# Summing the eight head masks of a PEER gate tile on VectorE, before a single transpose, instead of in PSUM by eight transposes

## The chip, the cores and the metric

The kernel runs on the 8 cores of one Trainium2 chip, each with its own tokens and with no exchange between cores. The metric is the device time of the slowest core in microseconds (us), lower is better. TensorE is called PE, its weight loads PEld, VectorE DVE, ScalarE ACT, GpSimd POOL.

## What is computed

One layer of a decoder trunk. The part that matters here is the PEER block, a mixture over 16384 single-neuron experts with 8 heads. The reference, cut to it:

```
sc = einsum('thpk,pnk->thpn', q, sub_keys)        # per head: 128 + 128 key scores
v1, i1 = top_k(sc[:, :, 0], 16); v2, i2 = top_k(sc[:, :, 1], 16)
cand = v1[..., :, None] + v2[..., None, :]        # expert score = sum of two key scores
top, pos = top_k(cand, 16)
g = softmax(top)
act = gelu(einsum('td,thkd->thk', xb, expert_u[eidx])) * g
out = einsum('thk,thkd->td', act, expert_v[eidx])
```

The kernel gathers nothing. It works through all experts densely: for each token and each head an expert's gate is exp(score - shift) where the score is at or above the head's threshold (the middle between the 16th and 17th best score), and zero elsewhere. The eight heads' gates are added, multiplied by gelu of the expert's activation, and go against the expert's output row.

## The kernel before

Each core has 1152 tokens (1024 of a prompt, 128 samples): `NTILE` = 9 tiles of 128. After the projections and the top-k stage, which sets threshold and shift of each token and head (`thb`), comes the loop over experts: 32 groups (`NGRP`) of 4 chunks (`GCH`) of 128 experts. One group has three stages, one behind the other on PE's queue:

- Stage A (L857, L859): for each of the 4 chunks 128 rows of `pu` are transposed (L321, copied out by ACT L326 and DVE L329) and multiplied with the tokens, 3 blocks of 384 tokens by 16 matmuls. ACT applies gelu and writes `AT` (experts on partitions, tokens along the free axis).
- Gate stage (L886 to L894): for each of 9 token tiles and 8 heads, which makes 72 steps, two matmuls of 512 columns (L886, L889) put the scores of 128 tokens for 512 experts into a PSUM bank (tokens on partitions); four banks rotate. ACT writes exp of it to `Eb` (L892), DVE compares the scores with the threshold and multiplies by `Eb` into `Gb`, bf16 (L894). Both rotate over four buffers. The gate has tokens on partitions and `AT` has experts there, so four 128x128 matmuls against the identity (L869, in `issue_gt`) transpose each head's `Gb`. They accumulate in PSUM over the heads, so that the sum over heads costs no further instruction. Behind head 7, DVE multiplies the sum into `AT` (L874). A list (`LAG` = 3) issues the transposes of a head three heads later than its scores.
- Stage O (L906, L913): 48 blocks of 4 matmuls of `Vb` with `AT`, and one DVE addition into `PT` for each block.

A small class `Sched` puts each instruction on its engine's queue in the order in which the code is written, and adds a semaphore wait for each tile that is read or overwritten. Only PE leaves out waits on itself; DVE waits on its own semaphore where it reads what it wrote. All four `Vb` loads of the next group wait for stage O, and the third `Ustg` load stands behind them on POOL's queue.

Of the kernel before, what the change touches and what calls it, by code (L numbers as in the profile page):

```python
# [7 lines left out]
BF16 = mybir.dt.bfloat16  # L8
AF = mybir.ActivationFunctionType
ALU = mybir.AluOpType  # L10
# [10 lines left out]
GCH = 4  # L21
# [135 lines left out]
def build_program(dbg=False, upto=99):  # L157
# [57 lines left out]
    V = lambda fn, r=(), w=(): S.op("vector", fn, r, w)  # L215
    A = lambda fn, r=(), w=(): S.op("scalar", fn, r, w)
    G = lambda fn, r=(), w=(): S.op("gpsimd", fn, r, w)
    T = lambda fn, r=(), w=(): S.op("tensor", fn, r, w)
# [5 lines left out]
    with gst:  # L224
        def gsb(name, shape, dt):
# [9 lines left out]
        ident_b = gsb("ident_b", [128, 128], BF16)  # L235
# [11 lines left out]
          r=["ident_f"], w=["ident_f"])  # L247
# [5 lines left out]
        with tst:  # L253
# [15 lines left out]
            for c in range(8):  # L269
                p, pn = pa.next()  # L270
                T(lambda e, p=p, c=c: e.transpose(out=p[:, 0:13], in_=chv_tm[0:13, c * 128:(c + 1) * 128],
                                                  identity=ident_f[0:13, 0:13]),
                  r=["chv_tm", "ident_f"], w=[pn])
# [4 lines left out]
              r=["chv"], w=["chv"])  # L278
            V(lambda e: e.tensor_scalar(out=chv[:, :, 13], in0=chv[:, :, 13], scalar1=-8.0, scalar2=None, op0=ALU.mult),
              r=["chv"], w=["chv"])  # L280
            V(lambda e: e.memset(BDa[:], 0.0), w=["BDa"])
            V(lambda e: e.memset(BDx[:], 0.0), w=["BDx"])
            for c in range(8):
                for hh in range(2):
                    DMA(BDa[hh * 64:(hh + 1) * 64, c, hh * 64:(hh + 1) * 64], lru_wa[2 * c + hh], "BDa",
                        r=[], w=["BDa"], eng="gpsimd")
# [5 lines left out]
            for p_ in range(2):  # L292
                p, pn = pa.next()
# [406 lines left out]
        if upto >= 2:  # L700
            est = ExitStack()
            with est:
                def esb(name, shape, dt):
                    return est.enter_context(nc.sbuf_tensor(uq(name), list(shape), dt))
# [99 lines left out]
                if upto >= 3:  # L804
# [10 lines left out]
                    Vb = esb("Vb", [128, GCH, DM], BF16)  # L815
                    AT = esb("AT", [128, GCH, NTOK], BF16)
                    Ebuf = Rot([(esb("Eb%d" % i, [128, 512], BF16), "Eb%d" % i) for i in range(4)])
                    Gbuf = Rot([(esb("Gb%d" % i, [128, 512], BF16), "Gb%d" % i) for i in range(4)])
                    Kx1 = Rot([(esb("Kx1_%d" % i, [128, GCH, 128], BF16), "Kx1_%d" % i) for i in range(2)])
                    Kx2 = esb("Kx2", [128, GCH, 128], BF16)  # L820
                    V(lambda e: e.tensor_copy(out=Kx2[:], in_=KT[:, 1, :].unsqueeze(1).to_broadcast([128, GCH, 128])), r=["KT"], w=["Kx2"])
# [17 lines left out]
                    for grp in range(NGRP):  # L839
# [7 lines left out]
                        for cc in range(GCH):  # L847
# [6 lines left out]
                            for tt in range(3):  # L854
                                p, pn = psS
                                for dc in range(16):
# [1 line left out]
                                                                                   start=(dc == 0), stop=(dc == 15)), r=[utn, "h2T"], w=[pn])  # L858
                                A(lambda e, p=p, cc=cc, tt=tt: e.activation(out=AT[:, cc, tt * TT:(tt + 1) * TT], in_=p[:, 0:TT],  # L859
                                                                            func=AF.Gelu_apprx_tanh), r=[pn], w=["AT"])  # L860
                        LAG = 3
                        pgs = {}

                        def issue_gt(i, h, gbf, gbn):
                            if h == 0:
                                pgs[i] = psG.next()
                            pg, pgn = pgs[i]
                            for cc in range(GCH):
                                T(lambda e, pg=pg, gbf=gbf, cc=cc, h=h: e.matmul(  # L869
                                    pg[:, cc * 128:(cc + 1) * 128], lhsT=gbf[:, cc * 128:(cc + 1) * 128], rhs=ident_b[:],  # L870
                                    start=(h == 0 and cc == 0), stop=(h == 7 and cc == GCH - 1), skip_group_check=True),
                                  r=[gbn, "ident_b"], w=[pgn])
                            if h == 7:
                                V(lambda e, pg=pg, i=i: e.tensor_tensor(out=AT[:, :, i * 128:(i + 1) * 128],  # L874
                                                                        in0=pg[:].rearrange("p (c t) -> p c t", t=128),
                                                                        in1=AT[:, :, i * 128:(i + 1) * 128], op=ALU.mult),
                                  r=[pgn, "AT"], w=["AT"])

                        pend = []
                        for i in range(NTILE):  # L880
                            for h in range(8):
                                idx = i * 8 + h
                                pd, pdn = psD.next()
                                eb, ebn = Ebuf.next()
                                gbf, gbn = Gbuf.next()
                                T(lambda e, pd=pd, h=h, i=i, k1=k1: e.matmul(pd[:], lhsT=qT[:, 2 * h, i * 128:(i + 1) * 128],  # L886
                                                                             rhs=k1[:].rearrange("p a b -> p (a b)"), start=True, stop=False),
                                  r=["qT", k1n], w=[pdn])
                                T(lambda e, pd=pd, h=h, i=i: e.matmul(pd[:], lhsT=qT[:, 2 * h + 1, i * 128:(i + 1) * 128],  # L889
                                                                      rhs=Kx2[:].rearrange("p a b -> p (a b)"), start=False, stop=True),  # L890
                                  r=["qT", "Kx2"], w=[pdn])
                                A(lambda e, pd=pd, eb=eb, idx=idx: e.activation(out=eb[:], in_=pd[:], func=AF.Exp, bias=thb[:, 1, idx:idx + 1]),  # L892
                                  r=[pdn, "thb"], w=[ebn])
                                V(lambda e, pd=pd, eb=eb, gbf=gbf, idx=idx: e.scalar_tensor_tensor(  # L894
                                    out=gbf[:], in0=pd[:], scalar=thb[:, 0, idx:idx + 1], in1=eb[:], op0=ALU.is_ge, op1=ALU.mult),
                                  r=[pdn, "thb", ebn], w=[gbn])
                                pend.append((i, h, gbf, gbn))
                                if len(pend) > LAG:
                                    issue_gt(*pend.pop(0))
                        while pend:  # L900
                            issue_gt(*pend.pop(0))
                        for dc in range(16):
                            for tt in range(3):
                                po, pon = psO.next()
# [120 lines left out]
```

How the kernel before makes its waits and increments, by code:

```python
            def body(engobj):  # L130
                for (fn, waits, inc) in per_eng[eng_name]:
                    for s, v in waits.items():
                        engobj.wait_ge(sems[s], v)
                    ins = fn(engobj)
                    ins.then_inc(sems[inc[0]], inc[1])
                if eng_name == "sync":
                    for (s, v) in final:
                        engobj.wait_ge(sems[s], v)
```

## Time and profile before

| | us |
|---|---|
| two runs: median (lowest, highest) | 7516.64 (7512.82, 7520.46) |
| the profiled execution: its own time | 7523.59 |
| its span, slowest core (core 4) | 7522.1 |
| spans of the eight cores | 7436.5 to 7522.1 |
| busy in the span: PE, DVE, ACT, POOL | 5279.4, 3745.9, 2378.3, 429.9 |

The page profiles one execution on the slowest core. A group of instructions has a line of the kernel, an engine and an operation, what is written and read, and how often; then the busy time, the mean duration of one in ns, and the engine's idle time in front of them with what ended it. Where consecutive instructions overlap, their durations sum to more than the time that they take; the distance from start to start is then the pace. PEclk is the granted TensorE clock as a share of 2.4 GHz.

### The profile page before, as it was taken

Reading aid. Unit: us, or ns where it says so; the run is one execution under the profiler, and the core shown is the slowest. Engines: PE = TensorE matmul, PEld = TensorE weight load, DVE = VectorE, ACT = ScalarE, POOL = GpSimd, SP = SyncE. Lnnn points to the kernel's source line nnn. Section 1 sums busy time; section 2 is a strip of 40 time slices with the busy share of each in tenths; the row PEclk is TensorE's granted clock in tenths of the full one; section 3 lists DMA queues with packets and bytes.
Section 4 is the critical chain, followed back from the end, with each engine's and each line's share of the span. In section 5 each row is a group of like instructions: output and inputs, shape, how many; then the busy total and the mean of one; then the engine's idle time right before and its main releaser. Section 6 shows DMA issues by size and latency. Waiting matters only on the chain.

```text
span 7522.1 us, 108697 instructions; the slowest of 8 cores (7436.5 to 7522.1 us)
## 1 busy us (share of the span) xinstructions
PE 5279.4 (70%) x33771; PEld 2633.1 (35%) x33771; DVE 3745.9 (50%) x6722; ACT 2378.3 (32%) x3526; POOL 429.9 (6%) x596
## 2 busy tenths in 40 slices
PE   5144466545720188888888888888888888888882
PEld 1112233212310044444444444444444444444441
DVE  0432334111069856545654665465456545654664
ACT  0243420001100044334433443353344334433431
POOL 2201000102200000000000000000000000000000
PEclk9566688777865599999999999999999999999995
DMA  7236244756610111121112112111211121111103
GB/s 122 84 34 65 33 53 71 136 93 124 97 16 0 26 26 24 24 46 24 24 28 41 24 24 42 28 24 24 43 26 24 23 46 24 24 36 33 24 18 117
DMA packets 264396, 336.51 MB, mean 45 GB/s; under 512 B 177728, under 2 KB 186184, under 8 KB 257050
## 3 DMA queue, kind: packets, MB, share of 16 engines
q0 software_dynamic: 240448, 235.18, 20.6%
q1 hardware_dynamic: 23392, 94.38, 4.2%
q8 instruction: 293, 4.80, 0.3%
q14 instruction: 263, 2.15, 0.1%
HBM read 533.83 MB, written 30.83 MB: 75 GB/s over the span
## 4 chain that ended last, share of the span: by engine, by line
PE 55%; DMA 14%; DVE 14%; issue 9%; ACT 6%; POOL 1%; DVEq 0%; SPq 0%; ACTq 0%; POOLq 0%
PE pf L906 14%; PE pf L857 11%; PE pf L869 7%; DMA Ustg<-pu 6%; PE pf L886 5%; PE pf L889 5%; PE pf L446 4%; DVE Gb L894 4%; DMA xr<-xm 3%; DMA wada<-w_ada 3%; PE pb L321 2%; PE pf L718 2%; PE pf L361 2%; DVE PT L913 1%; ACT AT L859 1%
## 5 line engine op out<-in xcount | busy, mean ns | idle before, releaser
L894 DVE SCALAR_TENSOR_TENSOR Gb<-pf,thb,Eb 128x512 bf16<-128x512 f32 x2304 | 1574.3, 743 | 396.3 <-ACT Eb L892 367.8
L892 ACT ACTIVATE Eb<-pf,thb 128x512 bf16<-128x512 f32 x2304 | 1506.5, 687 | 234.2 <-PE pf L869 171.4
L906 PE MATMUL pf<-AT,Vb 128*128 128x384 bf16 x6144 | 1219.3, 328 | 105.9 <-DVE PT L913 34.2
L857 PE MATMUL pf<-h2T,UT 128*128 128x384 bf16 x6144 | 1119.7, 338 | 236.6 <-ACT AT L859 236.6
L913 DVE TENSOR_TENSOR PT<-pf,PT 128x384 f32<-128x384 f32 x1488 | 829.5, 557 | 452.3 <-PE pf L906 414.9
L869 PE MATMUL pf<-ident_b,Gb 128*128 128x128 bf16 x9216 | 892.3, 219 | 213.1 <-DVE Gb L894 206.4
L869 PEld LDWEIGHTS pf<-ident_b,Gb 128*128 128x128 bf16 x9216 | 564.9, 97 | 990.7 <-issue 983.3
L889 PE MATMUL pf<-Kx,qT 128*128 128x512 bf16 x2304 | 882.2, 383 | 0.0
L886 PE MATMUL pf<-Kx,qT 128*128 128x512 bf16 x2304 | 881.7, 383 | 0.0
L857 PEld LDWEIGHTS pf<-h2T,UT 128*128 128x128 bf16 x6144 | 595.5, 101 | 719.2 <-issue 389.5
L906 PEld LDWEIGHTS pf<-AT,Vb 128*128 128x128 bf16 x6144 | 502.2, 97 | 816.1 <-issue 614.2
L329 DVE COPY UT<-pb 128x1024 bf16<-128x1024 bf16 x128 | 88.5, 691 | 1186.4 <-PE pf L857 879.2
L326 ACT ACTIVATE UT<-pb 128x1024 bf16<-128x1024 bf16 x128 | 131.0, 1023 | 1461.9 <-PE pb L321 1461.7
L859 ACT ACTIVATE AT<-pf 128x384 bf16<-128x384 f32 x384 | 188.2, 490 | 1042.6 <-PE pf L857 847.9
L361 PE MATMUL pf<-wada,cT 128*128 128x512 bf16 x768 | 233.8, 457 | 199.7 <-DMA wada<-w_ada 132.8
L446 PE MATMUL pf<-hT,win 128*128 128x512 bf16 (+1 forms) x1920 | 319.1, 328 | 10.4 <-DMA win<-w_in 10.4
L321 PE MATMUL pb<-ident_b,Ustg 128*128 128x128 bf16 x2048 | 152.4, 234 | 208.7 <-DMA Ustg<-pu 208.0
L221 POOL DMA_DIRECT2D Vb<-pv x128 | 67.7, 530 | 3673.4 <-PE pb L321 3668.3
L744 PE MATMUL pf<-KT,qT 128*128 128x128 bf16 x144 | 17.0, 282 | 359.4 <-ACT scs L749 358.3
L321 PE MATMUL pb<-ident_b,hb 128*128 128x128 bf16 x448 | 52.2, 309 | 281.7 <-DVE stats L395 234.7
L889 PEld LDWEIGHTS pf<-Kx,qT 128*128 128x128 bf16 x2304 | 227.2, 99 | 13.4
L886 PEld LDWEIGHTS pf<-Kx,qT 128*128 128x128 bf16 x2304 | 226.2, 98 | 14.3
(191 smaller groups left out, 3573.3 us busy)
## 6 DMA issues: line engine op xcount, KB each, us to landing
Ustg<-pu POOLq DMA_DIRECT2D x128, 512.0 KB, 9.6
Vb<-pv POOLq DMA_DIRECT2D x128, 512.0 KB, 8.8
wada<-w_ada POOLq DMA_DIRECT2D x192, 256.0 KB, 6.5
win<-w_in POOLq DMA_DIRECT2D x64, 512.0 KB, 7.3
xt<-xm SPq DMA_DIRECT2D x9, 1024.0 KB, 4.9
pre_d<-PRE SPq DMA_DIRECT2D x16, 576.0 KB, 2.8
xr<-xm SPq DMA_DIRECT2D x36, 256.0 KB, 5.4
x_d<-xr SPq DMA_DIRECT2D x36, 256.0 KB, 3.8
```

The costliest lines, as they stand in the source:

```text
L321: T(lambda e, p=p, j=j, dc=dc: e.transpose(out=p[:, j * 128:(j + 1) * 128], in_=src_bf[:, dc * 128:(dc + 1) * 128], identity=ident_b[:]), ...
L361: T(lambda e, p=p, g=g, nb=nb, kc=kc, wb=wb: e.matmul(p[:], lhsT=cT[:, g, kc, :], rhs=wb[:, nb * 512:(nb + 1) * 512], start=(kc == 0), sto ...
L446: T(lambda e, p=p, kc=kc: e.matmul(p[:, 0:n], lhsT=wb[:, kc, :], rhs=srcT[:, kc, c0:c0 + n], start=(kc == 0), stop=(kc == 15)), r=[wn, src ...
L857: T(lambda e, p=p, dc=dc, tt=tt, ut=ut: e.matmul(p[:, 0:TT], lhsT=ut[:, dc, :], rhs=h2T[:, dc, tt * TT:(tt + 1) * TT], start=(dc == 0), st ...
L859: A(lambda e, p=p, cc=cc, tt=tt: e.activation(out=AT[:, cc, tt * TT:(tt + 1) * TT], in_=p[:, 0:TT], func=AF.Gelu_apprx_tanh), r=[pn], w=[" ...
L869: T(lambda e, pg=pg, gbf=gbf, cc=cc, h=h: e.matmul(pg[:, cc * 128:(cc + 1) * 128], lhsT=gbf[:, cc * 128:(cc + 1) * 128], rhs=ident_b[:], s ...
L886: T(lambda e, pd=pd, h=h, i=i, k1=k1: e.matmul(pd[:], lhsT=qT[:, 2 * h, i * 128:(i + 1) * 128], rhs=k1[:].rearrange("p a b -> p (a b)"), s ...
L889: T(lambda e, pd=pd, h=h, i=i: e.matmul(pd[:], lhsT=qT[:, 2 * h + 1, i * 128:(i + 1) * 128], rhs=Kx2[:].rearrange("p a b -> p (a b)"), sta ...
L892: A(lambda e, pd=pd, eb=eb, idx=idx: e.activation(out=eb[:], in_=pd[:], func=AF.Exp, bias=thb[:, 1, idx:idx + 1]), r=[pdn, "thb"], w=[ebn])
L894: V(lambda e, pd=pd, eb=eb, gbf=gbf, idx=idx: e.scalar_tensor_tensor(out=gbf[:], in0=pd[:], scalar=thb[:, 0, idx:idx + 1], in1=eb[:], op0= ...
L906: T(lambda e, po=po, cc=cc, dc=dc, tt=tt: e.matmul(po[:, 0:TT], lhsT=Vb[:, cc, dc * 128:(dc + 1) * 128], rhs=AT[:, cc, tt * TT:(tt + 1) * TT],
L913: V(lambda e, po=po, dc=dc, tt=tt: e.tensor_tensor(out=PT[:, dc, tt * TT:(tt + 1) * TT], in0=po[:, 0:TT], in1=PT[:, dc, tt * TT:(tt + 1) * ...
```

## The change

The sum over heads moves from PSUM to SBUF. Head 0 of a tile writes its gate into a new accumulator `Ga` (two of them, used in turn, bf16, in place of the fourth `Gb`). Heads 1 to 7 write `Gb` (three buffers) as before, and a DVE addition `Ga` = `Ga` + `Gb`, all bf16 in SBUF, follows for each, issued one head late; the last of a tile comes directly behind the one for head 6. Only the finished sum is transposed: 4 matmuls for a tile instead of 32, and they stand behind the scores of head 3 of the next tile (for the last tile, behind everything). The multiplication into `AT` follows them as before. The stages A and O are as they were.

```diff
-                        LAG = 3
-                        pgs = {}
-                        def issue_gt(i, h, gbf, gbn):
-                            if h == 0:
-                                pgs[i] = psG.next()
-                            pg, pgn = pgs[i]
...
-                                    start=(h == 0 and cc == 0), stop=(h == 7 and cc == GCH - 1), skip_group_check=True),
-                                  r=[gbn, "ident_b"], w=[pgn])
-                            if h == 7:
+                        def issue_gt(i, ga, gan):
+                            pg, pgn = psG.next()
...
+                                    pg[:, cc * 128:(cc + 1) * 128], lhsT=ga[:, cc * 128:(cc + 1) * 128], rhs=ident_b[:],
+                                    start=True, stop=True), r=[gan, "ident_b"], w=[pgn])
...
+                                if h == 0:
+                                    V(lambda e, pd=pd, eb=eb, ga=ga, idx=idx: e.scalar_tensor_tensor(
+                                        out=ga[:], in0=pd[:], scalar=thb[:, 0, idx:idx + 1], in1=eb[:], op0=ALU.is_ge, op1=ALU.mult),
+                                      r=[pdn, "thb", ebn], w=[gan])
+                                else:
+                                    gbf, gbn = Gbuf.next()
...
+                                    if pend_add is not None:
+                                        pb_, pbn_ = pend_add
+                                        V(lambda e, ga=ga, pb_=pb_: e.tensor_tensor(out=ga[:], in0=ga[:], in1=pb_[:], op=ALU.add),
+                                          r=[gan, pbn_], w=[gan])
+                                    pend_add = (gbf, gbn)
+                                if h == 3 and pend_gt is not None:
+                                    issue_gt(*pend_gt)
+                                    pend_gt = None
+                            pb_, pbn_ = pend_add
+                            V(lambda e, ga=ga, pb_=pb_: e.tensor_tensor(out=ga[:], in0=ga[:], in1=pb_[:], op=ALU.add),
+                              r=[gan, pbn_], w=[gan])
+                            pend_gt = (i, ga, gan)
+                        issue_gt(*pend_gt)
```

On DVE, one tile in the middle of the gate stage before (the numbers behind the names tell the buffers apart):

```order
L874 TENSOR_TENSOR AT<-pf,AT 128x4x128
L894 SCALAR_TENSOR_TENSOR Gb_116<-pf,thb,Eb_112 128x512
L894 SCALAR_TENSOR_TENSOR Gb_113<-pf,thb,Eb_109 128x512
L894 SCALAR_TENSOR_TENSOR Gb_114<-pf,thb,Eb_110 128x512
L894 SCALAR_TENSOR_TENSOR Gb_115<-pf,thb,Eb_111 128x512
```

And a tile of DVE's queue in the changed kernel, from the additions for heads 4 and 5 of a tile to head 3 of the next:

```order
L900 TENSOR_TENSOR Ga_117<-Ga_117,Gb_115 128x512
L895 SCALAR_TENSOR_TENSOR Gb_114<-pf,thb,Eb_112 128x512
L900 TENSOR_TENSOR Ga_117<-Ga_117,Gb_113 128x512
L907 TENSOR_TENSOR Ga_117<-Ga_117,Gb_114 128x512
L890 SCALAR_TENSOR_TENSOR Ga_116<-pf,thb,Eb_109 128x512
L895 SCALAR_TENSOR_TENSOR Gb_115<-pf,thb,Eb_110 128x512
L895 SCALAR_TENSOR_TENSOR Gb_113<-pf,thb,Eb_111 128x512
L900 TENSOR_TENSOR Ga_116<-Ga_116,Gb_115 128x512
L895 SCALAR_TENSOR_TENSOR Gb_114<-pf,thb,Eb_112 128x512
L900 TENSOR_TENSOR Ga_116<-Ga_116,Gb_113 128x512
L868 TENSOR_TENSOR AT<-pf,AT 128x4x128
L895 SCALAR_TENSOR_TENSOR Gb_115<-pf,thb,Eb_109 128x512
```

The eight mask instructions of a tile and its one multiplication remain, and seven additions have come between them. Two additions, those for heads 6 and 7, stand side by side and share `Ga`; the others have a mask instruction between them.

On PE, the end of a group's gate stage and the first row of stage O, before:

```order
L886 MATMUL pf<-Kx_0_117,qT 128x512
L889 MATMUL pf<-Kx_119,qT 128x512
L869 MATMUL pf<-ident_b,Gb_116 128x128 x4
L886 MATMUL pf<-Kx_0_117,qT 128x512
L889 MATMUL pf<-Kx_119,qT 128x512
L869 MATMUL pf<-ident_b,Gb_113 128x128 x4
L869 MATMUL pf<-ident_b,Gb_114 128x128 x4
L869 MATMUL pf<-ident_b,Gb_115 128x128 x4
L869 MATMUL pf<-ident_b,Gb_116 128x128 x4
L906 MATMUL pf<-AT,Vb 128x384 x192
```

The same place in the changed kernel:

```order
L865 MATMUL pf<-ident_b,Ga_117 128x128 x4
L881 MATMUL pf<-Kx_0_118,qT 128x512
L884 MATMUL pf<-Kx_120,qT 128x512
L881 MATMUL pf<-Kx_0_118,qT 128x512
L884 MATMUL pf<-Kx_120,qT 128x512
L881 MATMUL pf<-Kx_0_118,qT 128x512
L884 MATMUL pf<-Kx_120,qT 128x512
L881 MATMUL pf<-Kx_0_118,qT 128x512
L884 MATMUL pf<-Kx_120,qT 128x512
L865 MATMUL pf<-ident_b,Ga_116 128x128 x4
L915 MATMUL pf<-AT,Vb 128x384 x192
```

Between the last tile's scores and stage O, PE has four transposes left instead of sixteen, and they wait for the last addition.

## Rows read from the trace of the kernel before

**Rows 1.** Part 4 of the page: the chain that ended last, by engine.

```profile
PE 55%; DMA 14%; DVE 14%; issue 9%; ACT 6%; POOL 1%; DVEq 0%; SPq 0%; ACTq 0%; POOLq 0%
```

**Rows 2.** Busy time by stage of one group: A, gate, O.

```profile
core 4: us, PE busy (x) PEld busy (x) DVE busy (x) ACT busy (x) POOL busy (x), PEclk, DMA share, GB/s
3497.00:3542.50 45.50, 34.87 (x229) 20.38 (x227) 2.07 (x3) 9.70 (x15) 1.75 (x4) 0.96 0.46 90
3542.50:3602.80 60.30, 52.30 (x435) 26.66 (x433) 54.03 (x81) 49.10 (x74) 0.00 (x0) 0.97 0.01 2
3602.80:3644.90 42.10, 39.81 (x218) 17.41 (x219) 27.70 (x50) 1.02 (x1) 2.09 (x4) 1.00 0.02 3
```

**Rows 3.** Part 5 of the page: the groups of the gate stage.

```profile
L894 DVE SCALAR_TENSOR_TENSOR Gb<-pf,thb,Eb 128x512 bf16<-128x512 f32 x2304 | 1574.3, 743 | 396.3 <-ACT Eb L892 367.8
L892 ACT ACTIVATE Eb<-pf,thb 128x512 bf16<-128x512 f32 x2304 | 1506.5, 687 | 234.2 <-PE pf L869 171.4
L869 PE MATMUL pf<-ident_b,Gb 128*128 128x128 bf16 x9216 | 892.3, 219 | 213.1 <-DVE Gb L894 206.4
```

**Rows 4.** Timeline in a gate stage: start us, us, engine, line, what.

```profile
3545.67 1.41 DVE L894 SCALAR_TENSOR_TENSOR Gb<-pf,thb,Eb 128x512 bf16<-128x512 f32 x2 [10.92 <-ACT Eb L892]
...
3563.19 0.38 PE L886 MATMUL pf<-Kx,qT 128*128 128x512 bf16 x1
...
3563.41 0.38 PE L889 MATMUL pf<-Kx,qT 128*128 128x512 bf16 x1
...
3563.63 0.38 PE L869 MATMUL pf<-ident_b,Gb 128*128 128x128 bf16 x4
...
3563.85 0.38 PE L886 MATMUL pf<-Kx,qT 128*128 128x512 bf16 x1
...
3566.90 0.68 DVE L874 TENSOR_TENSOR AT<-pf,AT 128x512 bf16<-128x512 f32 x1
...
3567.50 5.42 DVE L894 SCALAR_TENSOR_TENSOR Gb<-pf,thb,Eb 128x512 bf16<-128x512 f32 x8
...
3572.84 0.68 DVE L874 TENSOR_TENSOR AT<-pf,AT 128x512 bf16<-128x512 f32 x1
```

**Rows 5.** L894 in the first, seventh and last group (instructions, first and last start).

```profile
L894 DVE SCALAR_TENSOR_TENSOR Gb<-pf,thb,Eb x72: 739/740/752, 2654.3 to 2707.5; 128x512 bf16<-128x512 f32 x72
L894 DVE SCALAR_TENSOR_TENSOR Gb<-pf,thb,Eb x72: 739/740/751, 3545.7 to 3600.4; 128x512 bf16<-128x512 f32 x72
L894 DVE SCALAR_TENSOR_TENSOR Gb<-pf,thb,Eb x72: 739/741/752, 7253.8 to 7306.6; 128x512 bf16<-128x512 f32 x72
```

**Rows 6.** DVE groups that bound the price of the addition.

```profile
L671 DVE TENSOR_TENSOR xr<-xr,wtmp 128x512 f32<-128x512 f32 x36 | 24.9, 692 | 199.2 <-DMA xr<-xm 199.0 <-DVE wtmp L668 0.2
L913 DVE TENSOR_TENSOR PT<-pf,PT 128x384 f32<-128x384 f32 x1488 | 829.5, 557 | 452.3 <-PE pf L906 414.9 <-DVE PT L913 27.1 <-PE pb L321 7.9
L329 DVE COPY UT<-pb 128x1024 bf16<-128x1024 bf16 x128 | 88.5, 691 | 1186.4 <-PE pf L857 879.2 <-ACT UT L326 307.2
L841 DVE COPY Kx<-KT 128x512 bf16<-128x512 bf16 x32 | 13.3, 416 | 0.0
```

**Rows 7.** DVE timeline in the top-k stage: a chain of instructions that wait on DVE itself.

```profile
2298.46 4.96 DVE L768 TENSOR_TENSOR cand<-vtop 128x4608 f32<-128x4608 f32 x1
2303.52 2.74 DVE L776 MAX8 ctop<-cand 128x8 f32<-128x576 f32 x4
...
2308.42 0.74 DVE L778 MATCH_REPLACE8 wk<-ctop,cand 128x576 f32<-128x576 f32 x1
2309.08 2.73 DVE L781 MAX8 ctop<-wk 128x8 f32<-128x576 f32 x4
```

**Rows 8.** The clock: 2 us of a gate stage (columns of rows 2), then PE behind a load.

```profile
3548.00:3550.00 2.00, 2.00 (x12) 1.16 (x11) 1.61 (x3) 1.01 (x3) 0.00 (x0) 0.50 0.00 0
...
3510.73 4.02 PE L857 MATMUL pf<-h2T,UT 128*128 128x384 bf16 x16
...
3519.03 2.76 PE L857 MATMUL pf<-h2T,UT 128*128 128x384 bf16 x16 [0.79 <-ACT AT L859]
```

More of the change, by code:

```diff
@@ L817, in build_program @@
                     Ebuf = Rot([(esb("Eb%d" % i, [128, 512], BF16), "Eb%d" % i) for i in range(4)])
-                    Gbuf = Rot([(esb("Gb%d" % i, [128, 512], BF16), "Gb%d" % i) for i in range(4)])
+                    Gbuf = Rot([(esb("Gb%d" % i, [128, 512], BF16), "Gb%d" % i) for i in range(3)])
+                    Gacc = Rot([(esb("Ga%d" % i, [128, 512], BF16), "Ga%d" % i) for i in range(2)])
                     Kx1 = Rot([(esb("Kx1_%d" % i, [128, GCH, 128], BF16), "Kx1_%d" % i) for i in range(2)])
@@ L860, in build_program @@
                                                                             func=AF.Gelu_apprx_tanh), r=[pn], w=["AT"])
-                        LAG = 3
-                        pgs = {}
-                        def issue_gt(i, h, gbf, gbn):
-                            if h == 0:
-                                pgs[i] = psG.next()
-                            pg, pgn = pgs[i]
-                            for cc in range(GCH):
-                                T(lambda e, pg=pg, gbf=gbf, cc=cc, h=h: e.matmul(
-                                    pg[:, cc * 128:(cc + 1) * 128], lhsT=gbf[:, cc * 128:(cc + 1) * 128], rhs=ident_b[:],
-                                    start=(h == 0 and cc == 0), stop=(h == 7 and cc == GCH - 1), skip_group_check=True),
-                                  r=[gbn, "ident_b"], w=[pgn])
-                            if h == 7:
[L874 to L879, printed above, removed]
+                        def issue_gt(i, ga, gan):
+                            pg, pgn = psG.next()
+                            for cc in range(GCH):
+                                T(lambda e, pg=pg, ga=ga, cc=cc: e.matmul(
+                                    pg[:, cc * 128:(cc + 1) * 128], lhsT=ga[:, cc * 128:(cc + 1) * 128], rhs=ident_b[:],
+                                    start=True, stop=True), r=[gan, "ident_b"], w=[pgn])
+                            V(lambda e, pg=pg, i=i: e.tensor_tensor(out=AT[:, :, i * 128:(i + 1) * 128],
+                                                                    in0=pg[:].rearrange("p (c t) -> p c t", t=128),
+                                                                    in1=AT[:, :, i * 128:(i + 1) * 128], op=ALU.mult),
+                              r=[pgn, "AT"], w=["AT"])
+                        pend_gt = None
                         for i in range(NTILE):
+                            ga, gan = Gacc.next()
+                            pend_add = None
                             for h in range(8):
@@ L884, in build_program @@
                                 eb, ebn = Ebuf.next()
-                                gbf, gbn = Gbuf.next()
                                 T(lambda e, pd=pd, h=h, i=i, k1=k1: e.matmul(pd[:], lhsT=qT[:, 2 * h, i * 128:(i + 1) * 128],
@@ L893, in build_program @@
                                   r=[pdn, "thb"], w=[ebn])
[L894 to L901, printed above, removed]
+                                if h == 0:
[4 more added lines that the diff above has]
+                                    gbf, gbn = Gbuf.next()
+                                    V(lambda e, pd=pd, eb=eb, gbf=gbf, idx=idx: e.scalar_tensor_tensor(
+                                        out=gbf[:], in0=pd[:], scalar=thb[:, 0, idx:idx + 1], in1=eb[:], op0=ALU.is_ge, op1=ALU.mult),
+                                      r=[pdn, "thb", ebn], w=[gbn])
+                                    if pend_add is not None:
[5 more added lines that the diff above has]
+                                    issue_gt(*pend_gt)
+                                    pend_gt = None
+                            pb_, pbn_ = pend_add
[3 more added lines that the diff above has]
+                        issue_gt(*pend_gt)
                         for dc in range(16):
```

## The prediction

> **What bounds the kernel now.** I read the chain that ended last first, then the stages of one group, then single tiles. The chain is 55% PE and only 14% DVE [rows 1], and by itself that speaks for a change that takes matmuls away from PE. The stages say more. A group takes about 148 us: roughly 45 in stage A, 60 in the gate stage and 42 in stage O [rows 2]. In A and O DVE has air (2.07 us busy of 45.5, 27.7 of 42.1). In the gate stage it is busy for 54.0 of 60.3 us, and most of what is left lies before its first instruction.
>
> The pace inside the stage is the distance between starts. On DVE, the multiplications into `AT` of two tiles start at 3566.90 and 3572.84, so a tile takes 5.94 us; in between, eight mask instructions start 0.60 us behind the first of them and run for 5.42 us. That is (5.42 - 0.74) / 7 = 0.67 us for a head, though one lasts 743 ns: a DVE instruction starts some 0.08 us before its predecessor's record ends. On PE a head takes from 3563.19 to 3563.85, 0.66 us: two score matmuls of 0.22 us each and 0.22 us for four transposes [rows 4]. ACT's instruction lasts 687 ns [rows 3]. So three engines go side by side at 0.66 to 0.67 us a head, and DVE has the multiplication (0.60 us) on top.
>
> Is DVE's 0.66 its own, or is it held by PE? The first two masks of the stage tell: PE is several heads ahead, and 1.41 us for two still means starts 1.41 - 0.75 = 0.66 apart [rows 4]. It is DVE's own pace. So the tile is set by DVE: 8 x 0.66 + 0.60 = 5.88 us, of 5.94 measured. PE needs 8 x 0.66 = 5.28.
>
> **The change part by part.**
>
> Removed: 28 of 32 transposes of a tile, 28 x 0.055 = 1.5 us of PE (0.22 us for four [rows 4]), 14 us for a group and 444 us for the 32 groups. It is worth nothing on the path as long as DVE sets the pace, which it does more than before.
>
> Added: 7 additions for a tile, 63 for a group, 2016 in all, with bf16 in and out, in SBUF. The trace has no such instruction, so I bound it. The same operation in f32 on 512 elements takes 692 ns, on 384 elements 557 ns [rows 6]: 135 ns for 128 elements, 1.05 ns each, and a fixed part of 692 - 540 = 152 ns. That the addition takes 692 ns is the upper end. DVE copies 1024 bf16 elements from PSUM in 691 ns, as long as 512 f32 ones [rows 6], so it can take bf16 at two a cycle; then the addition is 152 + 270 = 422 ns. The nearest row agrees: the bf16 copy of 512 elements at 416 ns [rows 6], though it has one source. The lower end is four elements a cycle, 152 + 135 = 287 ns. I take 422, and on the queue 422 - 80 = 0.34 us (ends 0.61 and 0.21).
>
> The Trainium skill has a rule for this in "VectorE: DVE Perf Modes", section "The perf-mode tier table": a tensor_tensor on bf16 in SBUF runs at two elements a cycle and never at four, and any PSUM operand puts it at one. No row here has such an instruction; its PSUM side fits the 0.68 us of the multiplication into `AT` [rows 4]. By its 1224 ns for 2048 elements, an estimate for 512 would be about 424 ns, and the sum below would stay.
>
> Waits: each addition waits on DVE's own semaphore, since it reads `Ga`. Six of seven depend on instructions at least two back. In the top-k stage an instruction that waits in this way (MAX8 behind the fourth MATCH_REPLACE8, which reads what the first wrote) starts at 2309.08, while its predecessor ends at 2309.16: the overlap stays. One that needs its direct predecessor starts at 2303.52 against 2303.42: a gap of 0.10 us [rows 7]. So the seventh addition, directly behind the sixth, costs 0.08 + 0.10 = 0.18 us more, nine times a group: 1.6 us. Queued behind it is the next tile's first mask, whose `Eb` has long been there, so that it only shifts.
>
> Gained: DVE's own small waits in the stage. The first to the last mask takes 53.2, 54.7 and 52.8 us in three groups, 53.6 on the average [rows 5]; DVE's own work would be 71 x 0.66 + 8 x 0.60 = 51.7 us. The 1.9 us between are waits for PE and ACT, part of them while the clock is at half [rows 8]. With 1.0 us of DVE work a head and four score banks ahead, I count them as gone. PE needs 0.43 us a head, at half clock 0.86; ACT 0.69. Neither can hold DVE. A new tile takes 5.28 + 0.60 + 7 x 0.34 + 0.18 = 8.4 us. The transposes moved behind head 3 find `Ga` ready: the fifth head's scores, queued behind them, need a bank that only a later mask frees.
>
> The end of the stage: the last addition must end before four transposes can start (0.08 us, no overlap), and these run at half clock perhaps (another 0.2): 0.3 us.
>
> The clock behind the gate stage. PE, 98% full before, has 16 x 0.22 + 0.22 = 3.7 us of work in 8.4 us, and at the end it stands still while DVE works through the four heads that were ahead, some 4 us, and again behind the short transposes. In this trace the clock fell to half in the gate stage soon after PE's wait for the first masks (0.50 in the window [rows 8]). Restarts also begin at half clock: the first 16 matmuls behind a wait took 4.02 us, where 16 take 2.76 later on [rows 8]. I charge stage O with one such start, 1.3 us. The bounds are 0 (the clock holds) and 2 us (PE was fully bound for the 4 us).
>
> The Trainium skill, "TensorE: Matmul & The Clock Gate", section "Why this matters for your kernels", warns against idle gaps of PE above about 3 us between bursts, which put it back to half rate. The slow start at 3510.73, behind the wait for a load at the head of the group, fits it [rows 8]. By that rule the term of 1.3 us is due in each group, and without it the time would be 42 us lower.
>
> The sum for a group: 63 x 0.34 = 21.4, and 1.6, less 1.9, and 0.3, and 1.3: 22.7 us. Times 32 groups: +726 us. Stages A and O keep their instructions, DMAs and queues (POOL has no work in the gate stage [rows 2]), so that nothing is charged there. The profiled execution took 7523.59 us, so 8250 us; the runs' median is 7 us lower, so I say 8243 us, 9.7% above it.
>
> **The rivals.**
>
> B: every addition pays for its wait. If the semaphore costs 0.18 us at each of the other six too, 6 x 0.18 x 288 tiles = 311 us more: 8554. Against it stands the overlap kept in rows 7. 5%.
>
> C: additions at one element a cycle, 0.61 us: 2016 x 0.27 = 544 us more: 8787. For it: the operation shares L671's form, and every tensor_tensor in the trace is f32 somewhere and at that rate. Against it: the copies in rows 6. 8%.
>
> D: a smaller fixed part. 0.25 us on the queue is between my value and the lower end (0.21, which would give 7981): 2016 x 0.09 = 181 us less: 8062. The Trainium skill, "VectorE: DVE Perf Modes", section "The TRN2 errata", has a cycle table with 58 fixed cycles, from which 327 ns would be an estimate for this addition, and notes itself that measured fixed parts are about 150 cycles. Its 58 is contradicted by the 152 ns of rows 6. 6%.
>
> E, the other side, not slower: the masks are held by PE's stream after all, and without the transposes mask plus addition fit in ACT's step of 687 ns. Then a tile takes 8 x 0.687 = 5.5 us instead of 5.94, 9 x 32 x 0.44 = 127 us less: 7397. It decides from the point where the added work of a tile falls under about 0.65 us with the other terms (0.09 us an addition; 150 us over the kernel), which is below the fixed part of any row. For it speaks the PE share of the chain [rows 1]; against it the first two masks of the stage [rows 4]. 2%.
>
> **How the numbers follow.** A, the sum above, has 79%; its own range is 8130 to 8360 (the addition 0.04 us either way is 80 us, the clock term 0 to 2 us is 64 at most). The range for 8 in 10 adds D below and half of the way to B above: 8060 to 8480, leaving out C, B, E and the tails. The ends of the addition's price (7981, 8787) lie outside it, as the rows stand closer to the middle value. A measurement of this kernel can tell about 2% from no change. A to D are all slower by over 7%: slower 0.97, within 2% 0.02, faster 0.01.
>
> **What would show it.** The new addition group: x2016, near 422 ns (327, 692: D, C). DVE timeline: two multiplications into `AT` start 8.4 us apart, with an addition starting 0.66 us behind a mask and the next mask 0.34 behind it; in B 0.10 us gaps before each. DVE in the gate stage has no idle beyond the start and one wait at the end; the first to the last mask takes 73 to 75 us. Transposes: x1152. The granted clock in the gate stage below 0.9 and the first matmuls of stage O at half. I am wrong if DVE waits for ACT or PE within the stage, if the additions are not about 0.34 us apart from their neighbours, or if stages A and O change by more than 2 us a group.

## The result, and the profile after

The changed kernel takes 8271.06 us (median of 11 runs) beside 7561.62 us (10 runs) for the kernel before on the same chips: ratio 1.0968, 95% interval 1.0909 to 1.1026, slower. The prediction was 8243 us, from 7516.6 us, which is a ratio of 1.097. The profiled execution took 8193.72 us (7523.59 before). In some runs of every kernel here, the unchanged one too, the cores of a die or of both had a lower granted clock and the time was up to 6% longer; the ratios (not the medians) leave out the runs in which that is plain, so that a ratio is not the quotient of two medians, and differences under 1% are read below from the stages of a group, not from whole times.

The chain that ended last, by engine, from the page of the changed kernel:

```profile
PE 45%; DVE 20%; DMA 13%; issue 13%; ACT 8%; POOL 1%; DVEq 0%; SPq 0%; ACTq 0%; POOLq 0%
```

PE gave ten points of its share [rows 1], and DVE, ACT and issue took them. Busy time by stage of one group, in the order A, gate, O, for the changed kernel (columns as in rows 2):

```profile
3420.00:3467.70 47.70, 35.82 (x231) 21.02 (x229) 2.09 (x4) 9.71 (x15) 2.06 (x4) 0.93 0.46 87
3467.70:3547.90 80.20, 49.30 (x183) 12.15 (x180) 74.95 (x144) 50.10 (x74) 0.00 (x0) 0.91 0.00 1
3547.90:3589.00 41.10, 38.54 (x196) 16.36 (x197) 26.19 (x47) 0.00 (x0) 0.00 (x0) 0.96 0.00 1
```

The gate stage went from 60.3 us [rows 2] to 80.2 us, and DVE is busy for 75.0 of them. PE's matmul count there fell from 435 to 183, and its share fell. The other two stages hardly moved. The groups of DVE in the changed kernel:

```profile
L895 DVE SCALAR_TENSOR_TENSOR Gb<-pf,thb,Eb 128x512 bf16<-128x512 f32 x2016 | 1470.8, 741 | 0.1
L900 DVE TENSOR_TENSOR Ga<-Ga,Gb 128x512 bf16<-128x512 bf16 x1728 | 711.3, 412 | 0.0
L890 DVE SCALAR_TENSOR_TENSOR Ga<-pf,thb,Eb 128x512 bf16<-128x512 f32 x288 | 214.6, 745 | 361.1 <-ACT Eb L887 360.3
L907 DVE TENSOR_TENSOR Ga<-Ga,Gb 128x512 bf16<-128x512 bf16 x288 | 122.5, 425 | 30.1
```

An addition lasts 412 ns. L895 has 0.1 us of idle in front of it in the whole kernel, L900 none: within the stage DVE waits for no other engine. The 30.1 us in front of L907, the second of two additions side by side, are 0.10 us of idle at each of its 288 places. DVE's timeline of one tile in the changed kernel:

```profile
3481.99 0.68 DVE L868 TENSOR_TENSOR AT<-pf,AT 128x512 bf16<-128x512 f32 x1
...
3485.57 0.74 DVE L895 SCALAR_TENSOR_TENSOR Gb<-pf,thb,Eb 128x512 bf16<-128x512 f32 x1
3486.23 0.41 DVE L900 TENSOR_TENSOR Ga<-Ga,Gb 128x512 bf16<-128x512 bf16 x1
3486.74 0.43 DVE L907 TENSOR_TENSOR Ga<-Ga,Gb 128x512 bf16<-128x512 bf16 x1
3487.27 0.75 DVE L890 SCALAR_TENSOR_TENSOR Ga<-pf,thb,Eb 128x512 bf16<-128x512 f32 x1
...
3489.25 0.41 DVE L900 TENSOR_TENSOR Ga<-Ga,Gb 128x512 bf16<-128x512 bf16 x1
3489.58 0.74 DVE L895 SCALAR_TENSOR_TENSOR Gb<-pf,thb,Eb 128x512 bf16<-128x512 f32 x1
...
3490.58 0.68 DVE L868 TENSOR_TENSOR AT<-pf,AT 128x512 bf16<-128x512 f32 x1
```

From 3489.25 to 3489.58 is the pace of an addition, 0.33 us; the one in front of L907 takes 0.51 us. From one multiplication into `AT` to the next are 8.59 us here, 8.40 us in the tile behind it (3490.58 to 3498.98), where 5.94 stood before [rows 4]. The 0.19 us between the two lie in front of L890, which starts 0.53 us behind L907 at 64 such places of 2048, this one among them, and 0.34 us behind it at the others.

A group falls into four parts, which the start times of instructions bound. The table gives their means over the 32 groups and the eight cores of one profiled execution: the gate stage from its first to its last mask, its end from there to the first matmul of stage O, stage O from its first to its last matmul, and the rest to the next first mask, which is mostly stage A.

| us in a group | gate | end | stage O | A and start |
|---|---|---|---|---|
| before | 53.76 | 2.33 | 40.13 | 52.32 |
| changed | 73.57 | 3.40 | 41.07 | 52.22 |
| changed, second run (a1) | 73.58 | 3.39 | 41.08 | 52.57 |
| e1, additions left out | 52.68 | 1.67 | 41.11 | 52.63 |
| e2, additions beside all transposes | 73.67 | 2.50 | 40.91 | 52.47 |
| e3, accumulator in f32 | 91.99 | 3.93 | 41.72 | 53.00 |
| e5, last addition one mask later | 71.96 | 3.38 | 41.59 | 52.92 |
| e6, additions on POOL | 79.62 | 5.55 | 41.33 | 52.77 |
| e10, spare matmuls before stage O | 73.59 | 3.19 | 40.56 | 52.84 |
| e4, before with one load moved | 53.46 | 2.33 | 39.81 | 47.74 |
| e7, changed with that load moved | 73.60 | 3.41 | 41.10 | 47.35 |
| e8, e4 with two banks in stage A | 53.58 | 2.34 | 39.83 | 38.03 |

The change adds 19.8 + 1.1 + 0.9 - 0.1 = 21.7 us to a group, 695 us to 32 of them.

### The profile page after: what moved, and what is told of

Same layout as the page of the kernel before. It is cut to its first block, busy times and chain, and to the rows that moved or that the text cites. A ratio compares the mean times of both kernels' runs of the same rounds, so it can differ in the third digit from the quotient of the medians.

```text
span 8192.2 us, 94567 instructions; the slowest of 8 cores (8137.0 to 8192.2 us)
## 1 busy us (share of the span) xinstructions
PE 5238.5 (64%) x25707; PEld 2213.9 (27%) x25707; DVE 4412.1 (54%) x8738; ACT 2413.3 (29%) x3526; POOL 431.2 (5%) x596
## 4 chain that ended last, share of the span: by engine, by line
PE 45%; DVE 20%; DMA 13%; issue 13%; ACT 8%; POOL 1%; DVEq 0%; SPq 0%; ACTq 0%; POOLq 0%
PE pf L915 14%; PE pf L858 10%; PE pf L881 6%; DVE Gb L895 6%; DMA Ustg<-pu 5%; DVE Ga L900 4%; PE pf L446 4%; PE pf L884 4%; DMA wada<-w_ada 3%; ACT Eb L887 3%; PE pb L321 2%; DMA xr<-xm 2%; PE pf L718 2%; DVE PT L922 1%; ACT AT L860 1%
## 5 line engine op out<-in xcount | busy, mean ns | idle before, releaser
L887 ACT ACTIVATE Eb<-pf,thb 128x512 bf16<-128x512 f32 x2304 | 1540.3, 687 | 771.1 <-PE pf L884 429.4
L895 DVE SCALAR_TENSOR_TENSOR Gb<-pf,thb,Eb 128x512 bf16<-128x512 f32 x2016 | 1470.8, 741 | 0.1
L881 PE MATMUL pf<-Kx,qT 128*128 128x512 bf16 x2304 | 941.1, 408 | 758.0 <-DVE Gb L895 480.9
L915 PE MATMUL pf<-AT,Vb 128*128 128x384 bf16 x6144 | 1254.5, 337 | 105.5 <-DVE AT L868 34.1
L884 PE MATMUL pf<-Kx,qT 128*128 128x512 bf16 x2304 | 953.1, 414 | 0.0
L900 DVE TENSOR_TENSOR Ga<-Ga,Gb 128x512 bf16<-128x512 bf16 x1728 | 711.3, 412 | 0.0
L890 DVE SCALAR_TENSOR_TENSOR Ga<-pf,thb,Eb 128x512 bf16<-128x512 f32 x288 | 214.6, 745 | 361.1 <-ACT Eb L887 360.3
L865 PE MATMUL pf<-ident_b,Ga 128*128 128x128 bf16 x1152 | 134.5, 251 | 189.4 <-DVE Ga L907 187.0
```

The source lines that it names most:

```text
L900: V(lambda e, ga=ga, pb_=pb_: e.tensor_tensor(out=ga[:], in0=ga[:], in1=pb_[:], op=ALU.add), r=[gan, pbn_], w=[gan])
L915: T(lambda e, po=po, cc=cc, dc=dc, tt=tt: e.matmul(po[:, 0:TT], lhsT=Vb[:, cc, dc * 128:(dc + 1) * 128], rhs=AT[:, cc, tt * TT:(tt + 1) * TT],
```

## The experiments

**The changed kernel again (a1),** as the measure for e1, e2 and e5.

> The changed kernel again, on the same chip as the other three, to be the measure for them: about 1.095 times the kernel before.

8213.43 us, ratio 1.0905 (1.0783 to 1.1027).

**e1: the additions left out.** Heads 1 to 7 are computed and then dropped.

```diff
-                                    if pend_add is not None:
-                                        pb_, pbn_ = pend_add
-                                        V(lambda e, ga=ga, pb_=pb_: e.tensor_tensor(out=ga[:], in0=ga[:], in1=pb_[:], op=ALU.add),
...
-                            V(lambda e, ga=ga, pb_=pb_: e.tensor_tensor(out=ga[:], in0=ga[:], in1=pb_[:], op=ALU.add),
```

> The changed kernel without its 2016 additions: only head 0's gate reaches the transposes, heads 1 to 7 are computed by PE, ACT and DVE and then left out. It separates what taking 28 transposes a tile from PE is worth from what the additions cost. My theory (DVE sets the gate stage by itself): the nine instructions of a tile that are left take 5.88 us, so the first to the last mask takes 51.7 us instead of 53.6, at most 60 us less in all, and the short end of the stage with a half-speed clock gives up to 40 us of it back: 7460 to 7520 us beside 7516 for the kernel before. If the masks were held by PE's stream (rival E), a tile would take 5.5 us or less and the time would be 7400 us or lower. If PE's idleness alone were dear (the clock), it would be above 7560 us.

The whole time doesn't tell (ratio 1.0116, interval 0.9831 to 1.04). The stages do. The gate stage takes 52.7 us: 20.9 us less than in the changed kernel, and 1.1 less than before. Its end is 0.7 us shorter, and stage O 1.0 us longer. By these three columns, taking 28 of 32 transposes a tile from PE is worth 0.8 us a group when the additions cost nothing (the A column, 0.3 us apart, differs by as much between cores of one run). On cores 2 to 5 of this execution, where the low clock lasts 3.0 to 3.4 us of a stage O and not 4.7 to 7.7 as on the other four, stage O takes 40.8 us, and the worth is 1.1 us. Rival E, which wanted 49.5 us (nine tiles of 5.5), falls. My 51.7 us was 1 us low: of the waits in the stage, 1.1 us went and 1 us stayed.

**e2: the additions beside all transposes,** into a buffer nobody reads.

```diff
+                                    if h > 1:
+                                        V(lambda e, sp=sp, g_=prev[0]: e.tensor_tensor(out=sp[:], in0=sp[:], in1=g_[:], op=ALU.add),
+                                          r=[spn, prev[1]], w=[spn])
...
+                                    if h == 7:
+                                        V(lambda e, sp=sp, g_=gbf: e.tensor_tensor(out=sp[:], in0=sp[:], in1=g_[:], op=ALU.add),
+                                          r=[spn, gbn], w=[spn])
```

> The kernel before, all its transposes kept, with the same 63 additions a group put on DVE into a spare bf16 buffer that nobody reads (same places in DVE's order, the two last of a tile side by side). It takes the price of the additions alone, with PE as busy as before. My theory: 54 x 0.33 + 9 x 0.52 = 22.5 us a group less the 1.9 us of waits that go, 32 times: +660 us, 8175 us, and within 60 us of the changed kernel, a little below it since PE's clock holds before stage O. If part of the changed kernel's price were PE's or the clock's, this one would lie more than 100 us below it; if PE's relief had saved time in it, this one would lie more than 100 us above it.

8231.56 us, ratio 1.0835 (1.0667 to 1.1002); its profiled execution took 8170.37 us, beside the expected 8175. The gate stage takes 73.67 us, the changed kernel's 73.57: with or without the 28 transposes of a tile, the stage is as long. So the additions on DVE alone make the 19.8 us by which the gate stage grew. The end of the stage is 2.50 us here and 3.40 in the changed kernel, since no transpose waits for an addition here; that 0.9 us belongs to where the transposes stand. One sentence of mine fell: PE's clock doesn't hold before stage O, which is 0.8 us longer than before here too. The windows of this kernel around a stage O that starts at 3535.4 (columns as above, the granted clock third from the end):

```profile
3533.00:3535.40 2.40, 0.97 (x9) 0.49 (x7) 2.15 (x5) 0.00 (x0) 0.00 (x0) 0.50 0.00 0
3535.40:3539.40 4.00, 4.00 (x13) 1.89 (x14) 1.11 (x2) 0.00 (x0) 0.00 (x0) 0.50 0.00 0
```

And PE's timeline ahead of it:

```profile
3530.89 0.38 PE L872 MATMUL pf<-ident_b,Gb 128*128 128x128 bf16 x4 [0.18 <-DVE Gb L897]
3531.88 0.38 PE L872 MATMUL pf<-ident_b,Gb 128*128 128x128 bf16 x4 [0.61 <-DVE Gb L897]
3532.87 0.51 PE L872 MATMUL pf<-ident_b,Gb 128*128 128x128 bf16 x4 [0.61 <-DVE Gb L897]
3533.87 0.58 PE L872 MATMUL pf<-ident_b,Gb 128*128 128x128 bf16 x4 [0.49 <-DVE Gb L897]
```

Four transposes come every 1.0 us, with no idle time above 0.61 us in these rows and none above 0.78 us in the 10 us before the fall at 3533.0, and the clock still falls to half: their records grow from 0.38 to 0.51 and 0.58 us.

**e3: the accumulator in f32.**

```diff
-                                        V(lambda e, ga=ga, pb_=pb_: e.tensor_tensor(out=ga[:], in0=ga[:], in1=pb_[:], op=ALU.add),
+                                        V(lambda e, gf=gf, pb_=pb_: e.tensor_tensor(out=gf[:], in0=gf[:], in1=pb_[:], op=ALU.add),
...
-                            V(lambda e, ga=ga, pb_=pb_: e.tensor_tensor(out=ga[:], in0=ga[:], in1=pb_[:], op=ALU.add),
+                            V(lambda e, ga=ga, gf=gf, pb_=pb_: e.tensor_tensor(out=ga[:], in0=gf[:], in1=pb_[:], op=ALU.add),
```

> The changed kernel with the accumulator in f32 (one f32 buffer for the running sum, the last addition writes the bf16 accumulator that is transposed; the masks stay bf16). It measures the price of an addition when an operand is f32, which was rival C: 692 ns by the f32 row of the kernel before, 0.61 us on the queue instead of 0.33. My theory: 2016 x 0.28 = 564 us more than the changed kernel, 8780 us, and a tile of 10.4 us. If an f32 operand cost nothing here, or if DVE had slack in a tile, it would stay at 8215 us.

8924.12 us, ratio 1.1853 (1.1767 to 1.194). An addition of this kernel in DVE's groups:

```profile
L902 DVE TENSOR_TENSOR Gf<-Gf,Gb 128x512 f32<-128x512 f32 x1728 | 1177.7, 682 | 0.0
```

682 ns instead of 412. The gate stage grew by 18.4 us. 61 additions at 0.27 us more are 16.5 us. With one f32 buffer the next tile's first mask, which overwrites `Gf`, must also wait for the addition directly in front of it, which reads `Gf`:

```profile
3562.62 0.69 DVE L909 TENSOR_TENSOR Ga<-Gf,Gb 128x512 bf16<-128x512 f32 x1
3563.49 0.75 DVE L892 SCALAR_TENSOR_TENSOR Gf<-pf,thb,Eb 128x512 f32<-128x512 f32 x1 [0.17 <-DVE Ga L909]
```

In the mean over the eight cores it starts 0.87 us behind the start of that addition, where the changed kernel has 0.35. Less the 0.27 for the longer addition, this is 0.25 us more at each of eight places, 2.0 us, and the two terms together account for the 18.4 us. The kernel came out some 140 us above my 8780, of which the gate stage makes 25. Stage O (0.6 us longer) and its start (0.5 us) make 37 more; the rest lies in parts that the edit doesn't touch.

**e5: the last addition one mask later.**

```diff
+                                    if late is not None:
+                                        g0_, g0n_, pb_, pbn_ = late
+                                        V(lambda e, g0_=g0_, pb_=pb_: e.tensor_tensor(out=g0_[:], in0=g0_[:], in1=pb_[:], op=ALU.add),
...
+                            if i < NTILE - 1:
+                                late = (ga, gan) + pend_add
```

> The changed kernel with the last addition of each tile but the ninth put behind the next tile's first mask, so that it no longer needs its direct predecessor. My theory: the gap of 0.19 us (0.52 instead of 0.33) goes 8 times a group, 49 us in all (0.6%), and a tile takes 8.2 us instead of 8.4. If the 0.19 us were the price of two additions in a row and not of the dependence, or if something else set the tile, nothing changes.

8286.2 us, ratio 1.0976 (1.0756 to 1.1196): nothing to be seen in the whole time. In the stage it is exact: 73.57 to 71.96 us is 1.6 us, 0.20 us at eight places. In this kernel's DVE timeline the late addition (L896) has the normal pace of 0.33 us:

```profile
3584.55 0.74 DVE L891 SCALAR_TENSOR_TENSOR Ga<-pf,thb,Eb 128x512 bf16<-128x512 f32 x1
3585.22 0.41 DVE L896 TENSOR_TENSOR Ga<-Ga,Gb 128x512 bf16<-128x512 bf16 x1
3585.55 1.40 DVE L901 SCALAR_TENSOR_TENSOR Gb<-pf,thb,Eb 128x512 bf16<-128x512 f32 x2
```

This run takes away two things at once, the dependence on the direct predecessor and the place directly behind another addition. That it is the dependence is borne out by e3, where a mask that must wait for the addition directly in front of it stands idle for 0.17 us. Two additions side by side without a dependence were not run.

**e6: the additions on POOL** (a single execution).

```diff
-                                        V(lambda e, ga=ga, pb_=pb_: e.tensor_tensor(out=ga[:], in0=ga[:], in1=pb_[:], op=ALU.add),
+                                        G(lambda e, ga=ga, pb_=pb_: e.tensor_tensor(out=ga[:], in0=ga[:], in1=pb_[:], op=ALU.add),
```

> The changed kernel with all additions on POOL, which is idle in the gate stage. DVE is back at 5.88 us a tile, and POOL has seven additions in a row that depend on each other. By POOL's only addition in the trace of before (768 elements, f32 in and bf16 out, 3037 ns), one of 512 elements would take 2.0 us and a tile 14.2 us: 8.3 us x 288 = 2390 us more than before, about 9900 us. If POOL takes bf16 in 0.85 us or less, its seven additions fit beside DVE's tile, and the time falls to 7450 to 7520 us. In a mask instruction that lasts longer than 743 ns it would show that the two engines disturb each other.

8493.14 us, far from 9900, and still slower than additions on DVE (the gate stage takes 79.6 us, 73.6 there). POOL's and DVE's groups in this kernel:

```profile
L900 POOL TENSOR_TENSOR Ga<-Ga,Gb 128x512 bf16<-128x512 bf16 x1728 | 1988.1, 1151 | 1029.1 <-DVE Gb L895 790.2 <-POOL Ga L900 132.4 <-DVE Ga L890 3.2
L895 DVE SCALAR_TENSOR_TENSOR Gb<-pf,thb,Eb 128x512 bf16<-128x512 f32 x2016 | 1493.2, 750 | 739.5 <-POOL Ga L900 201.9 <-ACT Eb L887 155.9 <-POOL Ga L907 139.9
```

POOL takes 1151 ns an addition, 2.25 ns an element, where the f32-fed one that I had priced it by took 3.95. Seven of them in a chain, with gaps, are 8.8 us a tile (79.6 us for nine). A mask lasts 750 ns instead of 741: the engines hardly disturb each other.

**e10: spare matmuls before stage O.**

```diff
+                        pw, pwn = psG.items[psG.i % 2]
+                        for w_ in range(18):
+                            T(lambda e, pw=pw, k1=k1: e.matmul(pw[:], lhsT=ident_b[:], rhs=k1[:].rearrange("p a b -> p (a b)"),
```

> The changed kernel with 18 spare matmuls of 512 columns on PE at the end of each gate stage, between the last scores and the last four transposes, into the PSUM bank that these overwrite. They fill about 3.9 us of the time in which PE waits there for DVE, and touch no other engine. It takes the clock term of the prediction by itself. If the slow clock at the head of stage O is what makes that stage 0.9 us longer than before (41.1 against 40.1 us) and the last transposes slow, the stage falls to 39.8 to 40.2 us, the end of the gate stage by some 0.2 us, and the kernel by 30 to 45 us, a group by 1 to 1.5 us. If the spare matmuls last longer than the wait (at half clock they take 7.7 us), the end of the gate stage grows instead by up to 3 us a group. If the 0.9 us is something else, stage O stays at 41.1 us.

8287.75 us, ratio 1.0963 (1.084 to 1.1086); the whole time doesn't tell. Stage O fell from 41.07 to 40.56 us and the end from 3.40 to 3.19: 0.7 us a group, where I had expected 1 to 1.5. PE's timeline at one end of the gate stage, and the windows there and at the next group's:

```profile
3733.70 4.05 PE L912 MATMUL pf<-Kx,ident_b 128*128 128x512 bf16 x18
3738.60 0.38 PE L865 MATMUL pf<-ident_b,Ga 128*128 128x128 bf16 x4 [0.85 <-DVE Ga L907]
3740.03 1.46 PE L919 MATMUL pf<-AT,Vb 128*128 128x384 bf16 x8 [1.05 <-DVE AT L868]
```

```profile
3740.00:3744.00 4.00, 3.66 (x20) 1.73 (x20) 2.23 (x4) 0.00 (x0) 0.00 (x0) 1.00 0.00 0
3907.00:3910.10 3.10, 1.22 (x8) 0.44 (x7) 2.24 (x5) 0.00 (x0) 0.00 (x0) 1.00 0.00 0
3910.10:3914.10 4.00, 3.98 (x15) 2.01 (x16) 1.38 (x3) 0.00 (x0) 0.00 (x0) 0.57 0.00 0
```

Where the clock holds, eight matmuls of stage O take 1.46 us. In the next group it falls at the start of stage O all the same, behind the 2 us in which PE has only the short transposes and a wait. Over the eight cores, the first 4 us of stage O still had part of the low clock in 189 of 256 groups, 21 to 25 of 32 on each core. These 189 stages O take 40.88 us, the other 67 take 39.64. So a slow clock there does lengthen stage O, and the spare work keeps it away only in part.

**e4 and e7: one load moved,** in the kernel before and in the changed one.

```diff
-                            if n + 2 < 128:
+                            if n + 2 < 128 and (cc > 0 or grp == 0):
                                 load_u(n + 2)
                             if n + 1 < 128:
                                 do_T(n + 1)
+                            if cc == GCH - 1 and n + 3 < 128:
+                                load_u(n + 3)
```

> The kernel before, with one load moved: the Ustg load that stands behind the four Vb loads at a group's head is issued at the end of the stage A before, ahead of them. It should end PE's wait for that load (98.4 us in 31 groups in the trace of before) and the slow start behind it (about 1.9 us a group, 59 us): 157 us less, 7360 us, 0.979 times the kernel before. If the wait only moves to another load (the four Vb loads and this one share the DMA engines), nothing changes.

> The changed kernel with the same load moved. The gate stage is not touched by it, so that the gain should be the same as on the kernel before, 157 us: about 8060 us. If it gained clearly more or less, the change would have touched the head of stage A too.

e4: 7328.79 us, ratio 0.9746 (0.9708 to 0.9784). e7: 8107.95 us, ratio 1.0719 (1.0618 to 1.082). In the stages, A and its neighbours lose 4.6 us in e4 and 4.9 in e7, some 150 us in all. In this part the gain hardly depends on the change. e4 gains another 0.6 us a group in the gate stage and stage O, which e7 does not; fewer of its stages O start with part of the low clock (49 of 256, 115 before).

**e8: two banks in stage A,** on top of e4.

```diff
-                    psS = (pf[3], "pf3")
+                    psS = Rot([(pf[3], "pf3"), (pf[2], "pf2")])
...
-                                p, pn = psS
+                                p, pn = psS.next()
```

> The kernel before with the Ustg load moved as in the run e4_before_early_u, and with two PSUM banks in turn for stage A instead of one: the second is one of the two that the gate stage uses for its transposed sums and that stand empty in stage A. In the trace of before PE waits 230.5 us in 251 places for gelu to empty the one bank. Those waits should go: 7325 - 230 = 7095 us, 0.945 times the kernel before, and stage A with its neighbours 40 to 41 us instead of 47.7. It would stay above 7250 us if the load of Ustg, which has less time now, became what PE waits for.

7038.02 us, ratio 0.9337 (0.921 to 0.9464): faster than both kernels. PE's matmuls of stage A in this kernel:

```profile
L859 PE MATMUL pf<-h2T,UT 128*128 128x384 bf16 x6144 | 1036.1, 330 | 0.0
```

Their idle time, 236.6 us before (part 5 of the page of the kernel before), is gone, and the part of a group fell by 9.7 us more, 301 us in 31 of them, where I had expected 230. In the mean over the cores, the first matmul of a block starts 0.41 us behind the last of the block in front of it, and 1.21 us in e4: 0.80 us at 11 places is 8.8 us. The 12 blocks are 0.08 us shorter each, 0.9 us together; the low clock lasts 0.2 us of this part, 2.4 us in e4.

## Why the prediction was right

**What bounds the gate stage.** Right, and shown: DVE alone. e2 keeps PE's work of before and has the changed kernel's stage; e1 keeps DVE's masks, takes the transposes away and has almost the stage of before. L895 waits 0.1 us in the whole changed kernel.

**The removed transposes.** Costed at nothing, and e1 gives 0.8 to 1.1 us a group with its clock effect, 24 to 35 us beside 695.

**The price of an addition.** 422 ns from two rows of other kinds (a fixed part from f32 tensor_tensor, the rate from a bf16 copy [rows 6]); measured 412, and 425 with a direct predecessor. The pace is 0.33 us, 0.34 said. The Trainium skill, "VectorE: DVE Perf Modes", section "The perf-mode tier table", has two elements a cycle for a tensor_tensor on bf16 in SBUF and one for f32 in SBUF; 412 ns, beside 682 in e3 where the running sum is f32, agree. The 327 ns of rival D, an estimate from the cycle table in its section "The TRN2 errata", is ruled out by the measurement, as that section's own remark on a fixed part of about 150 cycles would have it. C is ruled out by the 412 ns, B by the 0.0 us of idle in front of L900.

**The dependence.** 0.18 us said for the seventh addition. The trace shows 0.51 against 0.33, and e5 takes away 0.20 us at each of eight places.

**The waits that go.** 1.9 us said. By the sum, 61 additions at 0.33 and eight dependences at 0.19 are 21.7 us; the stage grew by 19.8; so 1.9 us went. This is a difference and no measurement of its own: in e1, without additions, only 1.1 us went.

**The end of the stage.** My terms for it are the two last additions (0.34 + 0.34 + 0.18) and 0.3 us: 1.16 us. Measured: 1.07.

**The clock.** The mechanism was right, the term too large: 1.3 us said, 0.94 measured. This is the step that was mis-sized. I charged every group with one slow start and took it that stage O had none before. But in the profiled execution of before, 115 of the 256 stages O of the eight cores have part of the low clock in their first 4 us (12 to 16 of 32 on a core); in the changed kernel all 256 do. The trace of before by itself has the price of one slow start: those 115 stages O take 40.87 us, the 141 without it 39.53 us. That is 1.34 us, so the price was right and the number of new starts was not: 141 of 256 groups make 0.74 us a group. The other 0.2 us is the difference between 41.08 and 40.87 us; the low clock lasts 3.9 us of a stage O in the changed kernel, and 3.5 us of those 115. PE's last wait in the changed kernel, and how a slow start looks there, in the order of its last scores, the wait and stage O:

```profile
3546.32 0.59 PE L865 MATMUL pf<-ident_b,Ga 128*128 128x128 bf16 x4 [4.84 <-DVE Ga L907]
...
3540.00:3544.00 4.00, 1.08 (x4) 0.13 (x2) 4.00 (x9) 1.95 (x3) 0.00 (x0) 1.00 0.01 2
3544.00:3548.00 4.00, 0.63 (x5) 0.43 (x5) 2.76 (x6) 0.00 (x0) 0.00 (x0) 0.55 0.00 0
3548.00:3550.00 2.00, 2.00 (x7) 1.01 (x8) 0.50 (x1) 0.00 (x0) 0.00 (x0) 0.50 0.00 0
3550.00:3552.00 2.00, 2.00 (x11) 0.91 (x8) 0.78 (x3) 0.00 (x0) 0.00 (x0) 0.69 0.04 8
```

Seven matmuls in the first 2 us at half clock, eleven or more later. I also said that the clock within the gate stage would be below 0.9; it is 0.91 on the average, and costs nothing there, as said.

**The sum.** 22.7 us a group said, 21.7 measured: the additions' pace (0.6 us), the clock term (0.4). The profiled execution rose by 670 us and not by 695: before's slowest core came to its first mask at 2654.3 us [rows 5], the changed kernel's at 2608.1, and this takes 46 us off the difference. That spread of the stages in front is not the change's. That a ratio of 1.097 was said and 1.0968 came out is in part luck: 726 us were said, and the lowest runs, 8214.83 and 7512.82 us, lie 702 us apart (1.093), the profiled executions 670 us (1.089). Two slips of the forecast bear on nothing measured: the upper bound of 8480 us was to be half way to B, which from 8360 is 8457, and E's 7397 us starts from the profiled execution where the other rivals start from the median.

## What to carry to other kernels

A sum in PSUM that rides on matmuls is free as long as PE keeps up (0.66 us a head here, as DVE's own); moving it to the engine that sets the stage costs its full price, however much work it takes from PE. Where several engines run at the same pace, look at stretches in which one of them is known to be ahead (here the first masks of a stage) to see whose pace it is. And the page's idle columns of PE in a stage nobody meant to change (a single PSUM bank, a load queued behind four others) were worth 6.6% in e8, while the edit at hand cost 9.7%.

## What the runs showed of the hardware that was not expected

The granted clock falls to half without a long pause. In e2, at the end of the gate stage, PE had four transposes of 128 columns every 1.0 us. In the last 10 us before the fall it stood idle for 0.78 us at most in the group shown, and for 1.3 us at most in any group where it fell in the last 6 us before stage O. The clock was already at half when stage O began in 215 of 256 groups of the eight cores. The Trainium skill, "TensorE: Matmul & The Clock Gate", section "Why this matters for your kernels", asks for no idle gaps above about 3 us between bursts; there was none here, and the clock fell all the same, so that this advice alone does not keep it up. The changed kernel's own case (4.84 us of wait) fits it.

In e6, POOL's addition costs 1151 ns for 512 bf16 elements beside masks of DVE that stay at 750 ns (741 in the changed kernel).
